# Windowed attention by pairs of heads, with the mask added on VectorE and V as the stationary operand

### What is the reference?

```python
def window_attention(q, k, v, ck, cv, sink, scale):      # latent tokens; softmax in fp32
    ...                                                  # kb, vb: the key blocks n-1, n, n+1 of query block n
    valid = ((jnp.abs(qpos[:, :, None] - kpos[:, None, :]) <= WINDOW)
             & (kpos[:, None, :] >= 0) & (kpos[:, None, :] < N))
    s_loc = jnp.einsum('bnqhgd,bnjhd->bnhgqj', qb, kb).astype(jnp.float32) * scale
    s_loc = jnp.where(valid[None, :, None, None], s_loc, -jnp.inf)
    s_ctx = jnp.einsum('bnqhgd,bchd->bnhgqc', qb, ck).astype(jnp.float32) * scale
    s_sink = ...                                         # one learned score for each head
    p = jax.nn.softmax(jnp.concatenate([s_loc, s_ctx, s_sink], axis=-1), axis=-1)
    ...
    o = jnp.einsum('bnhgqj,bnjhd->bnqhgd', p_loc, vb) + jnp.einsum('bnhgqc,bchd->bnqhgd', p_ctx, cv)

def trunk_layer(x, mod, p, layer, ctx, rope):
    ...
    h = rms_norm(x, p['norm1']) * (1.0 + scale1) + shift1
    mixed, own = mixing_sublayer(h, p, layer, ctx, rope)   # three attentions: differential, latent (MLA), windowed
    x = x + gate1 * mixed
    h = rms_norm(x, p['norm2']) * (1.0 + scale2) + shift2
    x = x + gate2 * expert_choice_ffn(h, p['w_router'], p['w_ff1'], p['w_ff3'], p['w_ff2'])
    return x, own
```

### What was edited?

SWA is written anew. A step treats two heads (a pair) of one query tile: the scores of the head on partitions 0 to 63 and of that on 64 to 127 are issued in turn, key range by key range, into two PSUM tensors, and without the mask products. q is scaled by the negative factor, so that one VectorE pass adds the mask, writes the scores to SBUF and takes the minimum, from which the shift comes; ScalarE takes the exponent in SBUF. Turned probabilities are copied by ScalarE for the first head and by VectorE for the second. V becomes the stationary operand (128x64) and the turned probabilities the moving one (128 columns); the two heads' products go to output partitions 0 to 63 and 64 to 127 and are issued in turn. The output so arrives transposed; the inverse sums, spread to a 128x512 matrix, are turned by four transposes for each query tile and multiplied in. Scores run two steps ahead of the turns and three ahead of the values. The split of the first gate weights moves into the last steps. The two layers are written out in Python on every engine instead of the hardware loop. The diff, cut:

```diff
-    put("mask_before", slice(0, P), np.where(p[None, :] >= p[:, None], 0.0, NEG))
-    put("mask_after", slice(0, P), np.where(p[None, :] <= p[:, None], 0.0, NEG))
+    mask = np.zeros((P, 4, P), np.float32)
+    mask[:, 0] = np.where(p[None, :] >= p[:, None], 0.0, BIG)
+    mask[:, 3] = np.where(p[None, :] <= p[:, None], 0.0, BIG)
+    put("mask", slice(0, P), mask.reshape(P, 4 * P))
     put("iota", slice(0, P), np.arange(CAP_L))
...
+def sw_window(t):
+
+
+    if t == PRT:
+        return [(T, KEYS, 0)], P, P, [PRT + 1]
+    lo = max(t - 1, 0)
+    n = (t + 1 - lo) * P
+    parts, tiles = [(lo * P, (t + 1) * P, 0), (NLAT, T, n)], list(range(lo, t + 1)) + [LT]
+    if t < LT - 1:
+        parts.append(((t + 1) * P, (t + 2) * P, n + P))
+        tiles.append(t + 1)
+    return parts, len(tiles) * P, (P if t == 0 else 0), tiles
+
...
-        sw_o = view(5632, 2, 512)
         sw_vraw = view(6656, T)
-        sw_p = [view(6656 + i * 512, 512) for i in range(2)]
+        sw_pt = view(0, 2, 2, 512)
+        sw_p = [view(7296 + i * 1024, 2, 512) for i in range(3)]
+        sw_r, sw_rb = view(10368, SW_J, P), view(10880, SW_J, P)
+        sw_nm, sw_sum = view(11392, 2, SW_H), view(11408, 2, SW_H)
+        sw_sink, sw_inv = view(11424, 2, SW_H), view(11440, 2, SW_H)
...
-            with pe.Fori(0, DEPTH) as l:
+            for l in range(DEPTH):
...
                 def sw_score(i):
-                    t, hd = divmod(i, SW_H)
-                    r = slice((hd % 2) * DH, (hd % 2 + 1) * DH)
-                    g = hd // (SW_H // SW_KV)
-                    j = MM["sw_s"] + i
-                    out = mm[j % 2]
-                    q = sw_q[r, hd // 2, t * P:(t + 1) * P]
-                    wait_mm_empty(pe, l, j)
-                    if t == PRT:
-                        last = pe.matmul(out[:, 0:P], q, sw_k[r, g, T:KEYS], start=True, stop=True)
-                    else:
-                        lo, hi = window(t)
-                        n = (hi - lo + 1) * P
-                        pe.matmul(out[:, 0:n], q, sw_k[r, g, lo * P:(hi + 1) * P], start=True, stop=False)
-
-                        masks = [(0, "mask_before")] * (t > 0) + [(n - P, "mask_after")] * (t < LT - 1)
-                        for at, name in masks:
-                            pe.matmul(out[:, at:at + P], ident, c_(name), start=False,
-                                      stop=(name == masks[-1][1]))
-                        last = pe.matmul(out[:, n:n + P], q, sw_k[r, g, NLAT:T], start=True, stop=True)
-                    last.then_inc(mm_full[j % 2], 1)
-
-                def sw_values(i, b):
-                    t, hd = divmod(i, SW_H)
-                    g = hd // (SW_H // SW_KV)
-                    if t == PRT:
-                        tile = PRT + 1
-                    else:
-                        lo, hi = window(t)
-                        tile = lo + b if b <= hi - lo else LT
-                    return sw_v[:, tile, g * DH:(g + 1) * DH]
-
-                def sw_after(s):
-                    for t in range(TT):
-                        if s == SW_H * (t + 1) + 3:
-                            turn_outputs(l, TR["sw"] + SW_TO[t], sw_o[:, t % 2, :], o_ready,
-                                         l * 3 * TT + (2 * TT + t + 1))
-
-                attention(l, SW_N, sw_score, lambda i: window_tiles(i // SW_H),
-                          lambda i: wait_mm_read(pe, l, MM["sw_s"] + i), lambda i: sw_p[i % 2],
-                          sw_values, DH, TR["sw"], SW_TP, OO["sw"], sw_after)
+                    t, j = divmod(i, SW_J)
+                    parts, _, _, _ = sw_window(t)
+                    g = j // (SW_J // SW_KV)
+                    if i >= 2:
+                        pe.wait_ge(sw_moved, l * 2 * SW_I + 2 * (i - 1))
+                    for lo, hi, at in parts:
+                        for half in range(2):
+                            r = slice(half * DH, (half + 1) * DH)
+                            c0 = (i % 2) * 512 + at
+                            last = pe.matmul(mm[half][:, c0:c0 + hi - lo], sw_q[r, j, t * P:(t + 1) * P],
+                                             sw_k[r, g, lo:hi], start=True, stop=True)
+                            if (lo, hi, at) == parts[-1]:
+                                last.then_inc(sw_scored, 1)
+
+                def sw_turn(i):
+                    n = len(sw_window(i // SW_J)[3])
+                    for half in range(2):
+                        pe.wait_ge(sw_exped, l * 2 * SW_I + (2 * i + half + 1))
+                        if i > 0:
+                            pe.wait_ge(sw_copied[half], l * SW_I + i)
+                        for b in range(n):
+                            last = pe.transpose(tp[:, half * 512 + b * P:half * 512 + (b + 1) * P],
+                                                sw_p[i % 3][:, half, b * P:(b + 1) * P], ident)
+                        last.then_inc(sw_turned_p, 1)
+
+                def sw_value(i):
+                    t, j = divmod(i, SW_J)
+                    tiles = sw_window(t)[3]
+                    g = j // (SW_J // SW_KV)
+                    if j == 0 and t > 0:
+                        pe.wait_ge(sw_kept, l * TT + t)
+                    for half in range(2):
+                        pe.wait_ge(sw_copied[half], l * SW_I + i + 1)
+                    for b, tile in enumerate(tiles):
+                        for half in range(2):
+                            last = pe.matmul(oo[0][half * DH:(half + 1) * DH, j * P:(j + 1) * P],
+                                             sw_v[:, tile, g * DH:(g + 1) * DH],
+                                             sw_pt[:, i % 2, half, b * P:(b + 1) * P],
+                                             start=(b == 0), stop=(b == len(tiles) - 1))
+                            if b == len(tiles) - 1:
+                                last.then_inc(sw_valued, 1)
+
+                def sw_turn_inverse(t):
+                    pe.wait_ge(sw_inv_ready, l * TT + t + 1)
+                    if t > 0:
+                        pe.wait_ge(sw_r_in, l * TT + t)
+                    for j in range(SW_J):
+                        last = pe.transpose(oo[1][:, j * P:(j + 1) * P], sw_rb[:, j, :], ident)
+                    last.then_inc(sw_inv_turned, 1)
+
+                for s in range(SW_I + 3):
+                    if s < SW_I:
+                        sw_score(s)
+                    if 2 <= s < SW_I + 2:
+                        sw_turn(s - 2)
+                    if s >= 3:
+                        sw_value(s - 3)
+                    if s >= 5 and s % SW_J == 1:
+                        sw_turn_inverse((s - 5) // SW_J)
 
                 def sw_turned():
-                    turn_outputs(l, TR["sw"] + SW_TO[PRT], sw_o[:, PRT % 2, :], o_ready, l * 3 * TT + 3 * TT)
-                    wait_t_read(pe, l, TR["sw"] + SW_TO[PRT])
+                    pe.wait_ge(sw_kept, l * TT + TT)
 
...
-                    copy(sw_q[:, m, :], mm[j % 2][:, 0:T], DH ** -0.5).then_inc(mm_empty[j % 2], 1)
+                    copy(sw_q[:, m, :], mm[j % 2][:, 0:T], -(DH ** -0.5)).then_inc(mm_empty[j % 2], 1)
...
+                def sw_exp(i):
+                    t, j = divmod(i, SW_J)
+                    width = sw_window(t)[1]
+                    for half in range(2):
+                        hd = 2 * j + half
+                        act.wait_ge(sw_moved, l * 2 * SW_I + (2 * i + half + 1))
+                        p_ = sw_p[i % 3][:, half, 0:width]
+                        act.activation(p_, p_, ACT.Exp, bias=sw_nm[:, t % 2, hd:hd + 1], scale=-1.0,
+                                       accum_out=sw_sum[:, t % 2, hd:hd + 1])
                         act.drain()
-                        act.sem_inc(mm_empty[j % 2], 1)
-                        if hd == SW_H - 1:
-
-                            act.wait_ge(sink_in, l * TT + (t + 1))
-                            act.activation(stat[:, 40:48], stat[:, 32:40], ACT.Exp).then_inc(sink_e, 1)
-                    elif s % 2 == 0 and s <= SW_N:
-                        turn_probs(l, TR["sw"] + SW_TP[s - 1], s - 1, win_tiles((s - 1) // SW_H))
-                    for t in range(TT):
-                        if s == SW_H * (t + 1) + 3:
-                            wait_t_full(act, l, TR["sw"] + SW_TO[t])
-                            copy(sw_q[:, :, t * P:(t + 1) * P],
+                for s in range(SW_I + 3):
+                    if s >= 4 and s % SW_J == 0:
+                        t = (s - 4) // SW_J
+                        act.wait_ge(sink_in, l * TT + (t + 1))
+                        act.activation(sw_sink[:, t % 2, :], sw_sink[:, t % 2, :], ACT.Exp).then_inc(sink_e, 1)
+                    if s >= 6 and s % SW_J == 2:
+                        t = (s - 6) // SW_J
+                        act.wait_ge(sw_inv_turned, l * TT + (t + 1))
+                        if t > 0:
+                            act.wait_ge(sw_kept, l * TT + t)
```

(112 more changed lines are left out.)

74 lines of the change are left out of this document (15 added, 59 removed).

### What does the profiler show before the change?

One profiled execution on the slowest core, in us unless ns is written; L12 is line 12 of the kernel. 1 busy time (PEld: TensorE's weight loads), 2 busy tenths in 40 slices (PEclk: granted clock), 3 DMA queues, 4 the chain that ended last, 5 costly groups with the idle time before them and its releaser, 6 DMA issues.

```text
span 3853.6 us, 48927 instructions
## 1 busy us (share of the span) xinstructions
PE 3554.9 (92%) x15830; PEld 2506.1 (65%) x15830; DVE 2309.5 (60%) x3038; ACT 1691.4 (44%) x2481; POOL 0.2 (0%) x4
## 2 busy tenths in 40 slices
PE   6999999999997999999979989999999979999995
PEld 2566766667774677777625667667677557777773
DVE  6344534452353789998873554446325279888994
ACT  5323133211212677777663332331111157777773
POOL 0000000000000000000000000000000000000000
PEclk9975999895598999999989999989658979999997
DMA  8310010020021688888763001001000239888882
GB/s 304 125 49 1 29 70 1 23 78 1 1 93 44 241 309 309 306 322 320 281 240 130 28 5 72 24 23 47 32 1 33 104 131 322 314 294 311 309 317 78
DMA packets 276503, 551.20 MB, mean 143 GB/s; under 512 B 13608, under 2 KB 19424, under 8 KB 275680
## 3 DMA queue, kind: packets, MB, share of 16 engines
q1 hardware_dynamic: 273024, 543.19, 39.5%
q10 hardware_dynamic: 3296, 5.67, 0.4%
HBM read 537.38 MB, written 11.44 MB: 142 GB/s over the span
## 4 chain that ended last, share of the span: by engine, by line
PE 82%; DVE 7%; ACT 4%; issue 3%; DVEq 2%; ACTq 2%; DMA 1%; SPq 0%
PE mm L1218 24%; PE mm L756 12%; PE mm L714 10%; PE oo L809 4%; PE mm L758 4%; PE mm L852 3%; PE mm L905 3%; PE tp L801 3%; PE mm L1015 2%; PE mm L1071 2%; PE mm L786 2%; PE mm L1184 2%; DVE w_lo L1743 2%; PE mm L1075 2%; PE oo L1197 1%
## 5 line engine op out<-in xcount | busy, mean ns | idle before, releaser
L1743 DVE TENSOR_TENSOR w_lo<-ring,w_hi 128x1024 fp32r<-128x1024 f32 x864 | 1028.6, 1221 | 106.6 <-ACT w_hi L1293 87.4
L1293 ACT ACTIVATE w_hi<-ring 128x1024 fp32r<-128x1024 f32 x864 | 909.9, 1060 | 303.8 <-PE mm L1218 262.0
L1827 DVE TENSOR_REDUCE stat<-mm 128x1 f32<-128x640 f32 (+3 forms) x240 | 159.1, 663 | 403.3 <-PE mm L1077 173.9
L1293 ACT ACTIVATE dw_hi<-ring 128x512 fp32r<-128x512 f32 (+1 forms) x168 | 104.4, 627 | 625.4 <-PE mm L758 620.1
L756 PE MATMUL mm<-h_hi,dw_lo 128*128 128x512 f32 (+1 forms) x672 | 327.0, 487 | 18.2 <-DVE dw_lo L1743 16.4
L1743 DVE TENSOR_TENSOR dw_lo<-ring,dw_hi 128x512 fp32r<-128x512 f32 (+1 forms) x168 | 114.8, 689 | 371.1 <-ACT dw_hi L1293 370.4
L758 PEld LDWEIGHTS mm<-h,ring 128*128 128x128 f32 (+1 forms) x1344 | 256.0, 190 | 61.1
L1356 ACT ACTIVATE scratch<-mm,stat 128x640 f32<-128x640 f32 (+3 forms) x240 | 159.4, 664 | 296.0 <-DVEq L2072 152.5
L714 PE MATMUL mm<-scratch,ring 128*128 128x512 f32 (+3 forms) x896 | 269.8, 455 | 5.8 <-ACT scratch L1293 5.8
L756 PE MATMUL mm<-h_hi,dw_hi 128*128 128x512 f32 (+1 forms) x672 | 269.3, 401 | 0.0
L756 PE MATMUL mm<-h_lo,dw_hi 128*128 128x512 f32 (+1 forms) x672 | 267.7, 398 | 0.0
(11 more groups left out here) (235 smaller groups left out, 5752.5 us busy)
## 6 DMA issues: line engine op xcount, KB each, us to landing
ring<-in_w_ff SPq DMA_DIRECT2D x384, 1024.0 KB, 5.3
ring<-in_w_ada SPq DMA_DIRECT2D x48, 1024.0 KB, 6.0
ring<-in_w_gate SPq DMA_DIRECT2D x24, 1024.0 KB, 6.8
ring<-in_w_in SPq DMA_DIRECT2D x16, 1024.0 KB, 10.3
ring<-in_w_o SPq DMA_DIRECT2D x8, 1024.0 KB, 7.8
x_spill<-x SPq DMA_DIRECT2D x2, 2560.0 KB, 9.8
ring<-in_w_br_da SPq DMA_DIRECT2D x4, 1024.0 KB, 7.0
ring<-in_w_br_mla SPq DMA_DIRECT2D x4, 1024.0 KB, 6.1
```

The lines of the kernel that those rows point to most:

```text
L1293: return act.activation(out, in_, ACT.Copy, scale=scale)
L1743: return dve.tensor_tensor(out, in0, in1, op)
L1827: return dve.tensor_reduce(stat[:, at:at + 1], mm[j % 2][:, 0:width], AX.X, ALU.max, negate=True)
```

### How long did it take before?

| | |
|---|---|
| measured time, median of 3 | 3815.74 us (3807.19 to 3866.91) |
| profiled execution, span | 3853.6 us |
| TensorE busy / VectorE busy / ScalarE busy | 92% / 60% / 44% of the span |
| chain that ended last | TensorE 82%, VectorE 7%, ScalarE 4%, issue 3% |
| SWA of layer 0: first latent score / first prompt score | 855.5 us / 1025.3 us |
| SWA of layer 1: last masked latent score / last prompt score | 2885.5 us / 2902.6 us |
| mean granted TensorE clock of the span | 0.889 of full speed |

### What did the forecast say?

The prediction took windowed attention as bound by TensorE: a pair falling from 12.2 to 7.1 us saves 142 us over two layers, so 3816 - 140 is about 3676. It predicted 3680 us, 8 in 10 between 3580 and 3785.

### Did it help?

New time over old: 0.9528, so faster.

The kernel became faster: 3648.03 us median of 4 runs (3633.48 to 3649.23) against 3813.05 us median of 4 (3807.19 to 3866.91). The ratio is 0.9528, with a 95% interval of 0.9454 to 0.9601. The span of the profiled execution is 3631.7 us; that of before, 3853.6, was of a run some 40 us above the median of before, so the two traces lie 222 us apart and the medians 165. Ratios here leave out runs that took over 1.5% longer than the kernel's fastest, so they can lie nearer to 1 than those of the medians.

What follows compares the result with a forecast made beforehand.

Steps and rivals of the forecast that it cites:

- the sum: Whole kernel: windowed attention's two layers save 142 us, other effects about cancel, so 3816 - 140 is about 3676 us.
- The stage is bound by TensorE, and the masks, scores and values set its time: Windowed attention: TensorE busy 169.5 of 170 us a layer; masks, scores, context, turns and values make 6.1 us a head.
- The masks cost 2.3 of a pair: Windowed attention on TensorE: dropping the mask products takes 2.3 us off a four-tile pair's 12.2.
- Neighbouring products on different halves run side by side: Score and value products on TensorE: an assumed overlap, giving about 2.4 us for a pair's scores and 2.3 for its values.
- Without the overlap a pair costs 11.6 of the 12.2, and only 17 us are won: Windowed attention: if the halves don't overlap, a pair costs 11.6 us and the kernel lands near 3800 us.
- A pair takes 7.1 us instead of 12.2 at 0.50: Windowed attention on TensorE: scores 2.4, turns 2.1, values 2.3 and turned inverses 0.3 us make 7.1 a pair.
- Scaling two layers of 170 us by 7.1/12.2 saves 142 us: Latent tiles of windowed attention, both layers: time shrinks in the ratio of pair costs, saving 142 us.
- the likeliest case: Windowed attention: halves overlap and a pair takes 7.1 us, giving 3680 us for the kernel.
- its second case: Windowed attention: denser work lifts the clock to full, a pair falls to 3.6 us, 240 us go, near 3575.
- 3816 - 140: Whole kernel: a saving of 140 us taken from 3816 us leaves about 3676 us.
- Written-out layers give a few more: Outside the scaled latent tiles: prompt tiles and constant waits may give a few us; filling and draining the pipeline take as much.
- VectorE and ScalarE stay under 3 us a pair and are off the path: Windowed attention: VectorE's two 0.69 us passes plus a copy, ScalarE's two of 0.68 plus a copy, each stay under 3 us.

### Why was the prediction right in its direction and size, and where it erred?

The prediction was 3680 us, in a range of 3580 to 3785; measured were 3648.03. The main cause of the gain is windowed attention: from its first to its last score it took 184 us in each layer in the profiled execution of before, and 57 after, while all of the span outside the two attentions stayed within 15 us in eleven traces (3247 to 3261). Two things made it shorter, of about equal weight. The steps need about half of TensorE's time at the same clock: a four-tile pair (two heads of one query tile) takes 3.1 us after, and 6.7 in a trace of the old code that was at 2.4 GHz. And the granted clock, 0.50 through the stage before, was back at 1.00 within 10 us; the old code needs 12.2 us for a pair at 0.50. That 3680 came so near to 3648 is in part luck: the two stages gave 254 us where the sum had 142, and outside of them some 90 us, which the sum did not have, went the other way (the point on 3816 below).

- **The stage is bound by TensorE, and the masks, scores and values set its time: right for the kernel before, half right after.** TensorE's products were 99% of the stage's chain of waits before. With the mask products put back into the new steps the stage took 69.6 us instead of 57.1; with V moving again and one head's values after the other's, 62.4. At full clock the products alone add 1.3 and 0.7 us to a pair, so 4.45 and 3.85 instead of 3.12.
- **The masks cost 2.3 of a pair: a little low.** With only the mask products left out of the old steps, a head took 4.64 us instead of 6.1, so 2.9 less for a pair, and the stage 145.6 us instead of 184.0: the context scores behind the masks fell from 0.72 to 0.43 as well.
- **Neighbouring products on different halves run side by side, which no row of before showed: right.** With the halves issued one after the other, the scores of a pair took 1.61 us instead of 1.13 and the values 1.51 instead of 1.02, and the stage 64.0 instead of 57.1.
- **Without the overlap a pair costs 11.6 of the 12.2, and only 17 us are won: this step missed.** With the overlap undone a pair took 4.15 us at full clock, where the old steps take 6.7, and the two stages together were still 240 us shorter than before. The gain did not hang on the overlap.
- **A pair takes 7.1 us instead of 12.2 at 0.50: right in size, as far as can be told.** No trace has a four-tile pair of the new steps at 0.50. The new groups at full clock, 1.08 + 1.02 + 1.02, doubled make 6.2, and 0.3 for the inverse sums 6.5, an estimate.
- **"Scaling two layers of 170 us by 7.1/12.2 saves 142 us": this step missed.** It took the clock of 0.50 as given in the likeliest case. The changed kernel was back at full clock within 10 us in both layers, and the two stages gave 254 us. The prediction had this as its second case, with 240 us and 3575, just below its own range; the 240 us came, the 3575 did not.
- **3816 - 140 leaves all else as it was: this missed too, the other way.** The rows that it used were those of a run of 3854 us, and their saving was taken from the median of 3816. The typical run before was 40 us quicker than its profiled one. With a span some 1.8 us below the time, and 3257 us outside of the two attentions, a run of 3813 has 554 us left for their four stages, where the traces have 595 and 602. After, 3648 leaves 395, of which 114 are windowed attention, so 281 for differential attention, which would be the low clock in both layers (two times 140); the trace of after, of its fastest run, has 127 and 140. These are estimates from single traces. The 159 us between 554 and 395, and 6 of the rest, are the 165 measured. In which stages a typical run of before has its 41 us less, no trace shows; the second one taken was again of a run of 3860.
- **Written-out layers give a few more: not seen in the medians.** With the loop put back the new kernel took 3644.84 us; with only the layers written out, the old one took 3857.22 against 3806.8, slower by 50 us between the medians, or by 0.95% (0.47 to 1.43) in the ratio. In the one trace of it all four stages had the low clock nearly throughout.
- **VectorE and ScalarE stay under 3 us a pair and are off the path: the second half missed.** At full clock TensorE's pair is itself only 3.1 us, and its products are just 51% of the chain of waits of the stage after; the exponents and copies of ScalarE are 28%. Two pairs in a row took 7.2 us where the chain passes through the exponents (867.73 to 874.94 in the trace after, with one turn of the inverse sums of 0.59) instead of twice 3.1. So time won on TensorE no longer counted in full: undoing the overlap added 1.03 us to each of eight four-tile pairs, and something to the others, but only 7 us to the stage, while TensorE's share of the chain rose to 73%.

What brings the clock back is left open. It hangs on none of the three product changes alone (mask products gone, halves in turn, V stationary): with any one undone, the clock was at 1.00 after 10 us. With all three undone inside the new steps it rose after some 55 us (120.8 us for the stage), in both layers; so the products matter, and the new order of the steps, or the scores in three products instead of two, may too. The stage also begins, old or new, behind a wait of TensorE of 2.6 to 3.4 us, and has the clock at 0.50 from its first 5 us on; no run fills this wait. The old steps kept 0.50 for the whole stage in seven of eight stages traced, with masks or without (145.6 us without), and rose after some 55 us in the eighth (133.1 us). The Trainium skill (TensorE: Matmul & The Clock Gate, What's actually happening) says that the low clock is the default and that activity releases it. In the second trace of the kernel before TensorE counts as busy for 160.00 of 160.00 us at 0.50, so the busy time of the profile does not tell when it is released.

### What carries over to other kernels?

Before a stage's saving is added up, read its granted clock: a stage that sits at 0.50 with TensorE busy all the time can lose nearly half its time without a product less (12.2 us for a pair became 6.7 in the same code), and whether a rewrite brings the clock back decides as much as its products do. When one engine's share of a stage is halved, read the chain of waits again: here TensorE went from 99% to 51% of it, and its further savings no longer counted in full. Count products in the program and not in the trace, where one fp32 product has two entries. Take the stage lengths of at least two executions, and compare them with the median, before taking a saving from it; here one untouched stage varied from 88 to 143 us. Heads of 64 can be issued in turn on both halves of the array for 0.5 us of 1.6, as long as neighbours in program order lie on different halves.

### What did the runs show of the hardware?

- The same code can take different times: differential attention took 88.6 us where the clock was mostly at 1.00, 142.5 us where it was almost wholly at 0.50, and times in between where the clock changed later in the stage.
- In every trace the clock is at 0.50 within 10 us of the start of these two attention stages. Five 128x512 products put into the wait ahead of differential attention did not keep it up: the stage began at 237, and from 245 the clock was 0.50; without them it had been 1.00 through the wait as well, and 0.50 from 240.
- fp32 products on different halves overlap: 1.61 us became 1.13 for scores on two row halves, 1.51 became 1.02 for values on two column halves.
- A 128x128 mask product through the identity was worth 0.80 us at 0.50 in the old steps (38.4 us for 48) and 0.26 us at 1.00 in the new ones (12.5 us for 48).
- Adding the mask, moving 128x512 scores to SBUF and taking their minimum in one VectorE pass took 0.75 us, the maximum alone 0.69.
